# Two-layer hybrid trunk on one core: reordered turns, spatial mixes and routing, with unread TensorE products in TensorE's waits

## The edit

`keep_busy(key, b, n)` puts n products of 128 x 512, from a weight slot already filled, into a bank of PSUM whose contents nobody reads before it is overwritten: 6 and 8 in each of the first two turns, 5, 6 and 10 in the third. ACT's `block_parts` copies each half to `hT_hi` right after scaling it. The reduction of one `w_ada` chunk is done before, not after, the second `u` piece, and DVE finishes it before the next `w_ada` sum. ACT writes the `w_hi` of the out projection's third and fourth pieces earlier. In layer 1 the mask is written into `qz` during the dense layer, not at the second turn, and in layer 0 after the first `hT_lo`. In the third turn the transposes of tile 0's tokens come after the transposes of tile 1's `xn`, with ACT and DVE reordered to match.

```diff
--- before.py
+++ after.py
@@ -628,8 +628,7 @@
                         scale, bias = scale_bias(kc)
                         a = act.activation(hT[:, kc, cols], block_bank(first, b, 0)[:, block_cols(kc)], ACT.Identity, scale=scale, bias=bias)
                     a.then_inc(hTf_act, 1)
-                if split:
-                    for j in range(2):
+                    if split:
                         act.wait_ge(hTf_act, PARTS[n] + 2 * b + j + 1)
                         act.wait_ge(hTf_dve, PARTS[n] + 2 * b + j + 1)
                         act.activation(hT_hi[:, 4 * j:4 * j + 4, cols], hT[:, 4 * j:4 * j + 4, cols], ACT.Copy).then_inc(hT_hi_ready, 1)
@@ -771,7 +770,7 @@
                 for i in range(NT):
                     act.activation(u_sb[:, i, :], bank(U_FIRST + i), ACT.Gelu_apprx_tanh).then_inc(gelu_ready, 1)
                 input_parts(3 * L + 1, branch_gain(L), (mT_ps, 4 * L), MIX_T, parts=range(0, 2))
-                advance(("out", L, 1, 0))
+                advance(("out", L, 0, 1))
                 sq = squares(lambda i: (sgu[:, i, :], None))
                 act.wait_ge(sgu_raw, L + 1)
                 for i in range(NT):
@@ -779,9 +778,8 @@
                 act.wait_ge(rstd_ready, NT * (L * NR + SGU + 1))
                 for i in range(NT):
                     act.activation(sgu[:, i, :], sgu[:, i, :], ACT.Copy, scale=rstd[:, L * NR + SGU, i:i + 1]).then_inc(sgu_ready, 1)
-                advance(("out", L, 0, 1))
+                advance(("out", L, 1, 1))
                 input_parts(3 * L + 1, branch_gain(L), (mT_ps, 4 * L), MIX_T, parts=range(2, 4))
-                advance(("out", L, 1, 1))
                 if L == 0:
                     load_forget(1)
                     load_spatial(1)
@@ -821,8 +819,8 @@
             act.wait_ge(ada_done, len(ada_order))
             block_parts(5, 0, modulation(1, 1), 12, MIX_T[0], split=False)
             norm_squares(2, NR + POST_MIX, 1)
+            block_parts(5, 1, modulation(1, 1), 12, MIX_T[0], split=False)
             token_hi(0)
-            block_parts(5, 1, modulation(1, 1), 12, MIX_T[0], split=False)
             write_hi(act, main[1])
             token_hi(1)
             write_hi(act, main[2])
@@ -927,6 +925,15 @@
                     pool.wait_ge(ms_ready, NT * (request - 1) + i + n)
                     nc.gpsimd.tensor_tensor(rstd[:, request, tiles], ms[:, request, tiles], neg_half[:, tiles], ALU.pow).then_inc(rstd_ready, n)
 
+            def query_rows():
+
+                link(nc.gpsimd.memset(qz, 0.0))
+                for r in range(2):
+                    own = qz[:, r:H:2, :]
+                    a = nc.gpsimd.affine_select(out=own, in_=own, compare_op=ALU.not_equal, fill=-1.0, base=-r - 64 * (1 - r),
+                                                pattern=[[-2, H // 2], [0, T]], channel_multiplier=1)
+                a.then_inc(zeros, 1)
+
             def turn_inverses(request):
 
                 for i in range(NT):
@@ -940,14 +947,9 @@
                         pool.wait_ge(ss_ready, i + 1)
                         link(nc.gpsimd.tensor_scalar(ms[:, NORM_MIX, i:i + 1], ss[:, NORM_MIX, i:i + 1], 1.0 / D, EPS, ALU.mult, ALU.add))
                         nc.gpsimd.tensor_tensor(rstd[:, NORM_MIX, i:i + 1], ms[:, NORM_MIX, i:i + 1], neg_half[:, i:i + 1], ALU.pow).then_inc(rstd_ready, 1)
-                if L:
-                    pool.wait_ge(pv_ps, 2 * L)
-                link(nc.gpsimd.memset(qz, 0.0))
-                for r in range(2):
-                    own = qz[:, r:H:2, :]
-                    a = nc.gpsimd.affine_select(out=own, in_=own, compare_op=ALU.not_equal, fill=-1.0, base=-r - 64 * (1 - r),
-                                                pattern=[[-2, H // 2], [0, T]], channel_multiplier=1)
-                a.then_inc(zeros, 1)
+                if L == 0:
+                    pool.wait_ge(hT_lo_ready, 4)
+                    query_rows()
                 pool.wait_ge(gelu_ready, 4 * L + 1)
                 pool.wait_ge(wsp_landed, 16 * (L + 1))
 
@@ -957,6 +959,9 @@
                     inverse(L * NR + request)
                 turn_inverses(L * NR + POST_MIX)
                 if L == 0:
+                    pool.wait_ge(pv_ps, 2)
+                    pool.wait_ge(sil_ready, SD - 2)
+                    query_rows()
                     turn_inverses(POST_FFN)
 
             nc.gpsimd.iota(iota, pattern=[[1, T]], base=0, channel_multiplier=0, allow_small_or_imprecise_dtypes=True)
@@ -1208,8 +1213,8 @@
                     V.tensor_tensor(attn[:, i, :].rearrange("p (h d) -> p h d", h=H), bank(PV_FIRST + i).rearrange("p (h d) -> p h d", h=H),
                                     rsums[:, i, :].unsqueeze(2).to_broadcast([P, H, DH]), ALU.mult).then_inc(attn_raw, 1)
                 mean_square(L * NR + ATTN, AW)
+                finish(numbers[3] + 1)
                 advance(*out_ada[L][0], 1)
-                finish(numbers[3] + 1)
                 input_parts(3 * L + 1, branch_gain(L), (mT_ps, 4 * L), MIX_T, parts=range(0, 2))
 
                 dve.wait_ge(mix_ps, L + 1)
@@ -1263,9 +1268,9 @@
             renewed(NR + POST_MIX, 0, tmp, 2)
             normed(NR + POST_MIX, 0)
             weighted(NR + POST_MIX, 0, 1, y_mix, tmp)
+            renewed(NR + POST_MIX, 1, tmp, 2)
             dve.wait_ge(ada_done, len(ada_order))
             block_parts(5, 0, modulation(1, 1), 12, MIX_T[0], split=False)
-            renewed(NR + POST_MIX, 1, tmp, 2)
             normed(NR + POST_MIX, 1)
             block_parts(5, 1, modulation(1, 1), 12, MIX_T[0], split=False)
             token_lo(0)
@@ -1498,6 +1503,13 @@
                     l = product(dst, tokens(kc, b), (hi[:, k, :], lo[:, k, :]), kc == 0, kc == KC - 1)
                 return l
 
+            def keep_busy(key, b, n):
+
+                m = staged_at[key]
+                pe.wait_ge(hi_ready, m + 1)
+                for _ in range(n):
+                    mm(bank(b), w_hi[:, m % STAGED, 0:P], w_hi[:, m % STAGED, 0:HALF], start=True, stop=True)
+
             def block_entry(n, b):
                 return lambda kc: 4 * n + 2 * b + kc // 4 + 1
 
@@ -1574,7 +1586,9 @@
                         ada_reduce()
                     project("s", S_FIRST, 1, entry)
                 else:
+                    keep_busy(("in", 1, "s", 0), 3, 6)
                     block_transposed(2, 0, 0)
+                    keep_busy(("in", 1, "s", 0), 3, 8)
                     block_products(("in", 1, "s", 0), bank(S_FIRST), 0, block_entry(3, 0))
                     block_transposed(2, 1, 0)
                     block_products(("in", 1, "s", 1), bank(S_FIRST), 0, block_entry(3, 0))
@@ -1639,8 +1653,8 @@
                         for kb in range(qb + 1):
                             l = mm(dst, PT[:, 2 * h + kb if qb else 16 + h, :], v_sb[:, kb, h * DH:(h + 1) * DH], start=(kb == 0), stop=(kb == qb))
                     l.then_inc(pv_ps, 1)
+                ada_reduce()
                 project("u", U_FIRST, 1)
-                ada_reduce()
 
                 def branch_transposed(branch, src):
 
@@ -1682,7 +1696,9 @@
                 if L == 0:
                     pe.wait_ge(ada_done, nada[0])
                     first_three = (("gate", 0, 0), ("gate", 0, 1), ("up", 0, 0))
+                    keep_busy(("ffn", "gate", 0, 0), 5, 6)
                     block_transposed(1, 0, MIX_T[0])
+                    keep_busy(("ffn", "gate", 0, 0), 5, 8)
                     for b in range(NT):
                         for kind, s, h in first_three:
                             if (b, kind, h) == (0, "up", 0):
@@ -1726,17 +1742,29 @@
 
             pe.wait_ge(router_landed, 16)
             pe.wait_ge(ada_done, nada[0])
-            for i in range(NT):
-                block_transposed(3, i, MIX_T[0])
+
+            def routed_block(i):
+
                 pe.wait_ge(hTf_act, PARTS[5] + 2 * i + 2)
                 pe.wait_ge(hTf_dve, PARTS[5] + 2 * i + 2)
                 for k in range(KC):
                     l = mm(bank(2)[:, i * E:(i + 1) * E], hT[:, k, i * P:(i + 1) * P], w_r[:, k, :], start=(k == 0), stop=(k == KC - 1))
-                if i == NT - 1:
-                    l.then_inc(logit_ps, 1)
+                return l
+
+            def token_rows(i):
+
                 for k in range(KC):
                     l = nc.tensor.transpose(bank(4 * i, 2)[:, k * P:(k + 1) * P], hT[:, k, i * P:(i + 1) * P], ident[:, :])
                 l.then_inc(htok_ps, 1)
+
+            keep_busy(main[0], 5, 5)
+            block_transposed(3, 0, MIX_T[0])
+            keep_busy(main[0], 5, 6)
+            routed_block(0)
+            block_transposed(3, 1, MIX_T[0])
+            token_rows(0)
+            routed_block(1).then_inc(logit_ps, 1)
+            token_rows(1)
 
             pe.wait_ge(sel_ready, 1)
             pe.wait_ge(moe_consts, 1)
@@ -1745,6 +1773,7 @@
             mm(bank(2)[:, E:2 * E], tri_strict, sel[:, 1, :], start=False, stop=True)
```

(1 more changed line is left out.)

## The computation

```python
def token_mixer(h, w_in, ...):                      # per layer
    z = einsum('bsd,dc->bsc', h, w_in)              # columns: q, k, v, forget, u, s
    attn = forgetting_attention(q, k, v, log_f)     # causal softmax with a cumulative log gate
    uv = gelu(z[..., o4:])
    u, sv = uv[..., :512], layernorm_nobias(uv[..., 512:], g_v)
    sgu = u * (einsum('gts,bcsgd->bctgd', tril(w_spatial), sv) + b_spatial)   # the spatial mix
    merged = concatenate([rmsnorm(attn, g_out_attn), rmsnorm(sgu, g_out_sgu)], -1)
    return einsum('bsm,md->bsd', merged, w_out)

def reference(x, c, ...):
    c_act = silu(c)
    for l in range(2):
        mod = c_act @ w_ada[l] + b_ada[l]           # six modulation vectors
        h = rmsnorm(x, g_pre_mix[l]) * (1 + sc_m) + sh_m
        x = x + (1 + gt_m) * rmsnorm(token_mixer(h, ...), g_post_mix[l])
        h = rmsnorm(x, g_pre_ffn[l]) * (1 + sc_f) + sh_f
        y = swiglu(h, dense weights) if l == 0 else top-2-of-8 expert swiglu(h, ...)
        x = x + (1 + gt_f) * rmsnorm(y, g_post_ffn[l])
```

## Where the time went without the edit

| what | value |
|---|---|
| median of 3 runs | 1491.07 us (1491.03 to 1492.97) |
| profiled execution: its own time, its span | 1495.86 us, 1494.1 us |
| busy in the span: PE, DVE, ACT, POOL | 1428.9 us (96%), 1255.6 us (84%), 961.6 us (64%), 33.1 us (2%) |
| the chain that ended last: PE, DVE, ACT | 87%, 7%, 3% |
| PE busy from 545 us to the end (949.0 us) | 933.56 us, granted clock 0.99 |
| PE busy in the dense layer, 165 to 189 us | 24.00 of 24.00 us, granted clock 1.00 |
| one `w_lo` subtraction (DVE, line 401), one `w_hi` copy (ACT, line 395) | 2281 ns, 1909 ns in the mean |
| starts of consecutive 512-column products at full, at half clock | 0.23 us apart, 0.43 us apart |
| `xn` scaling of one tile (DVE, line 1061) in the second turn: tile 0, tile 1 | 0.75 us, 2.27 us |
| first turn: PE waits before the transposes of tile 0, before its first product (at 158.01 us) | 1.70 us, 2.97 us |
| first turn: the 24 products of the first two pieces of tile 0, to the transposes of tile 1 | 158.01 to 166.65 us |
| third turn: PE waits before the transposes of tile 0, before the logits of tile 0, before the gather | 1.17, 1.66, 1.56 us |
| third turn: logits of tile 0 and of tile 1 (16 products each), transposes of tile 0 and of tile 1 (8) | 2.56, 3.55 us; 1.07, 1.92 us |
| third turn: starts of consecutive gather products before and after 505.5 us | 0.21 us apart, 0.12 us apart |

### One profiled run, no edit

One profiled execution on the slowest core, in us unless ns is written; L12 is line 12 of the kernel. 1 busy time (PEld: TensorE's weight loads), 2 busy tenths in 40 slices (PEclk: granted clock), 3 DMA queues, 4 the chain that ended last, 5 costly groups with the idle time before them and its releaser, 6 DMA issues.

```text
span 1494.1 us, 17073 instructions
## 1 busy us (share of the span) xinstructions
PE 1428.9 (96%) x6877; PEld 1195.8 (80%) x6877; DVE 1255.6 (84%) x981; ACT 961.6 (64%) x812; POOL 33.1 (2%) x49
## 2 busy tenths in 40 slices
PE   4899899997998999999999999999999999999995
PEld 3887788886987788888888888888888888888884
DVE  6788687767688788998898898889899889889885
ACT  3565533435565577777777777767777767777773
POOL 2000000002000000000000000000000000000000
PEclk9999999999999799999999999999999999999997
DMA  9978587874676399999999999999999999999991
GB/s 346 327 272 265 182 304 281 287 256 168 221 266 225 114 360 375 373 369 367 362 335 362 379 364 366 380 331 362 366 374 356 377 364 338 371 362 370 363 382 64
DMA packets 211797, 473.78 MB, mean 317 GB/s; under 512 B 10832, under 2 KB 15096, under 8 KB 211712
## 3 DMA queue, kind: packets, MB, share of 16 engines
q1 hardware_dynamic: 205344, 468.83, 87.1%
q10 hardware_dynamic: 6368, 3.79, 0.9%
HBM read 471.54 MB, written 1.05 MB: 316 GB/s over the span
## 4 chain that ended last, share of the span: by engine, by line
PE 87%; DVE 7%; ACT 3%; issue 1%; DMA 1%; SPq 0%; POOL 0%; POOLq 0%; ACTq 0%; DVEq 0%
PE ps L1469 27%; PE ps L1471 26%; PE ps L1470 26%; DVE ada_acc L1003 2%; PE ps L1531 2%; DVE w_lo L401 2%; DMA raw<-in_w_in_dram 1%; ACT scratch L752 1%; ACT w_hi L395 1%; PE ps L1775 1%; PE ps L1776 1%; PE ps L1761 1%; PE ps L1618 1%; PE ps L1762 0%; PE ps L1440 0%
## 5 line engine op out<-in xcount | busy, mean ns | idle before, releaser
L401 DVE TENSOR_TENSOR w_lo<-raw,w_hi 128x2048 fp32r<-128x2048 f32 (+1 forms) x399 | 907.7, 2281 | 126.2 <-ACT w_hi L395 123.2
L395 ACT ACTIVATE w_hi<-raw 128x2048 fp32r<-128x2048 f32 (+1 forms) x399 | 760.8, 1909 | 217.6 <-PE ps L1471 201.4
L1469 PE MATMUL ps<-w_hi,hT_hi 128*128 128x512 f32 (+1 forms) x1248 | 492.2, 394 | 18.0 <-DVE hT_lo L1076 8.2
L1470 PE MATMUL ps<-w_lo,hT_hi 128*128 128x512 f32 (+1 forms) x1248 | 486.8, 390 | 0.0
L1471 PE MATMUL ps<-w_hi,hT_lo 128*128 128x512 f32 (+1 forms) x1248 | 486.5, 390 | 0.0
L1469 PEld LDWEIGHTS ps<-w_hi,hT_hi 128*128 128x128 f32 x1248 | 237.3, 190 | 69.0 <-issue 19.0
L1471 PEld LDWEIGHTS ps<-w_hi,hT_lo 128*128 128x128 f32 x1248 | 237.1, 190 | 49.4
L1470 PEld LDWEIGHTS ps<-w_lo,hT_hi 128*128 128x128 f32 x1248 | 237.6, 190 | 47.0
L1469 PE MATMUL ps<-w_hi,actT_hi 128*128 128x512 f32 x536 | 214.1, 399 | 0.0
L1471 PE MATMUL ps<-w_hi,actT_lo 128*128 128x512 f32 x536 | 209.3, 391 | 0.0
L1470 PE MATMUL ps<-w_lo,actT_hi 128*128 128x512 f32 x536 | 209.1, 390 | 0.0
(11 more groups left out here) (190 smaller groups left out, 809.9 us busy)
## 6 DMA issues: line engine op xcount, KB each, us to landing
raw<-in_w_gate_up_exp_dram SPq DMA_DIRECT2D x224, 1024.0 KB, 7.3
raw<-in_w_down_exp_dram SPq DMA_DIRECT2D x112, 1024.0 KB, 7.3
raw<-in_w_ada_dram SPq DMA_DIRECT2D x48, 1024.0 KB, 5.8
raw<-in_w_in_dram SPq DMA_DIRECT2D x20, 1024.0 KB, 6.2
raw<-in_w_gate_up_dense_dram SPq DMA_DIRECT2D x20, 1024.0 KB, 5.9
raw<-in_w_down_dense_dram SPq DMA_DIRECT2D x11, 1024.0 KB, 4.9
raw<-in_w_out_dram SPq DMA_DIRECT2D x8, 1024.0 KB, 5.5
raw<-in_w_gate_up_dense_dram SPq DMA_DIRECT2D x4, 512.0 KB, 3.6
```

The source lines that it names most:

```text
L395: act.activation(shaped(w_hi, m % STAGED, key), shaped(raw, slot, key), ACT.Copy).then_inc(hi_ready, 1)
L401: nc.vector.tensor_tensor(shaped(w_lo, m % STAGED, key), shaped(raw, n % RAW, key), shaped(w_hi, m % STAGED, key).bitcast(F32), ALU.subtra ...
L1469: mm(dst, s_hi, m_hi, start=start, stop=False, skip_group_check=True)
L1470: mm(dst, s_hi, m_lo, start=False, stop=False, skip_group_check=True)
```

## Expected

PE's chain of waits in the dense layer and experts was taken as the bound, so earlier savings arrive whole: 5.0 + 3.5 + 2.8 + 3.5 = 14.8 us, and 1491.1 - 14.8 = 1476.3 us. Predicted 1476 us, range 1471 to 1483.

## Timing with the edit

The kernel now needs 0.58% less time.

The changed kernel took 1484.36 us (median of 5 runs, 1484.0 to 1487.48) where the kernel before, measured beside it, took 1492.92 us (1491.03 to 1495.47). The ratio is 0.9942, with a 95% interval of 0.9931 to 0.9954: 8.6 us or 0.58% faster. The prediction wanted 14.8 us, 1.7 times as much.

A forecast was written before the change was run, and what follows sets the result against it.

The forecast's parts named there:

- the price of the turns: First, second and third turns: savings of 3.5, 2.8 and 3.5 us, said to arrive whole at the end.
- Spatial mixes: Mixes of both layers: earlier reduction, finish and `w_hi` remove PE's waits for `w_ada` chunks and `w_lo`, saving 5.0 us.
- the forecast for the chunk's waits: Spatial mixes: PE's waits for the finish of a `w_ada` chunk, 1.6 us in layer 0 and 2.0 in layer 1, go.
- First turn: First turn: fillers fit in the waits and keep the clock up, 3.0 us; earlier `hT_hi` about 0.5 us; 3.5 us.
- Moving the mask: Second turn: with POOL's mask moved away, DVE's scaling and `w_lo` get shorter, saving 2.4 us.
- Unread products in the second turn: Second turn: DVE sets its end and the slow clock was hidden; no cost counted for fillers there.
- Third turn: Third turn: full clock speeds logits, transposes, position products and gather, less 0.8 us for the last ten fillers; 3.5 us taken.
- both cases: Third turn: 4.7 us saved if the clock holds, about 2.7 us lost if it doesn't, ten fillers then taking 4.3 us.
- The base: Whole kernel: the time before the change, 1491.1 us, from which the predicted saving of 14.8 us was subtracted.

## Review

### Why the prediction was wrong: a saving of 15 us, of which 8.6 came

The main cause of the gain is the reordering around the spatial mixes. Alone on the kernel before it made the kernel 6.7 us faster (ratio 0.9955, interval 0.9942 to 0.9968), of the 8.6 us of the whole change. Everything else together, the products of `keep_busy` that nobody reads in three turns, the mask's new place and the turns' new order, was worth about 2 us by the difference of the two, whose intervals overlap, where the prediction had counted 9.8 us (3.5 us for each of the first and third turns, 2.8 us for the second). The direction was right. The step that failed is the price of the turns: a faster clock and a faster VectorE were counted at full length, and what they run into next was not.

- **Spatial mixes: 5.0 us predicted, 7.3 and 7.7 us by the two traces of the changed kernel.** The prediction removed TensorE's waits for a finished `w_ada` chunk (1.6 and 2.0 us) and for the third out piece's `w_lo` (0.7 and 0.8 us). These waits went, and in the first trace the stage became 3.7 and 3.6 us shorter, from 33.93 to 30.25 us and from 33.84 to 30.26 us. About 1.5 us in each layer came behind `sgu`'s transposes, where the waits for `w_lo` had been, twice their length; what the rest is was not traced. The 2.1 us ahead of them came about otherwise than predicted. Behind the mix TensorE now waits 1.2 and 1.6 us for the `hT_lo` of the first out products, which leaves little of the chunk's wait. But in the kernel before, the granted clock fell to 0.50 behind that wait in both layers, and in the changed kernel it stayed at 1.00 (as it did in both layers of all six traces with this reordering). With the unread products alone, which keep the wait for the chunk, the clock happened to hold in layer 0: `sgu`'s transposes came 12.71 us after `attn`'s, against 14.36 us before and 12.27 us with the reordering alone. By these single traces the clock gave about 1.6 us there and the shorter wait 0.4 us. So the forecast for the chunk's waits (1.6 and 2.0 us, 2.1 and 2.1 us measured) came near by luck: it missed a new wait and a gain in clock, which nearly make up for one another.

- **First turn: 3.5 us predicted, 1.2 us measured** (35.20 to 34.01, 33.99, 33.93 and 33.83 us in four traces). The clock did hold: the 12 first products ran 0.23 us apart instead of 0.43. But 1.7 us of it became a new wait, for the `w_lo` of the second piece. VectorE makes it after it has added tile 1 to `x`; before, the slow products outlasted it. The failed step was to price a faster TensorE by its own products and not by the next operand it needs. With the unread products alone a wait for `w_lo` showed up at the same place (0.9 us), and without any of them it was gone, so it comes with the faster clock.

- **Moving the mask: 2.4 us predicted, none that the time shows.** VectorE's scaling in the second turn fell from 2.27 to 0.75 us, as forecast. Without the unread products the turn took 31.34 us, where with the mixes' reordering alone it took 33.78 us: 2.4 us, of the 2.8 us predicted for the mask and the earlier `hT_hi` together. In the dense layer, though, the same GpSimd work stretched two groups of VectorE's sums from 0.48 and 5.48 us to 1.47 and 6.85 us, and TensorE waited 1.63 us for the `w_lo` behind them; the stage grew from 167.59 to 169.43 us. With the mask put back the dense layer took 167.46 us, the second turn 34.24 us, and the kernel kept the ratio of 0.9942 (interval 0.9930 to 0.9955). The prediction looked only at the place that the mask left. The Trainium skill, in "SBUF — State Buffer", section "Who interferes with whom", says that GpSimd and VectorE share one pair of ports as an exclusive lock, which the loser waits for. The trace of the kernel before agrees for the scaling: it began at 365.64 us, GpSimd's memset ran to 367.37 us, and the scaling ended 0.54 us after that, at 367.91 us.

- **Unread products in the second turn: counted as harmless, cost 0.9 to 2.1 us.** The prediction said that the slow clock was hidden here, and it was: without them the turn took 31.34 and 31.30 us. With them it took 32.22 and 33.41 us. The first tile's products ended early at full clock, TensorE then stood 3.16 us instead of 1.63 us before tile 1's transposes, and the granted clock of the next 3 us was 0.55 instead of 1.00. The slow stretch had moved from a hidden place to one that the end waits for.

- **Third turn: 3.5 us predicted, by the traces 2.9 us once, 0.7 us once and minus 0.3 us once** (23.23, 25.43 and 26.39 us with all the unread products, the 25.43 us with the mask put back; 26.09 us before). In all three the clock fell in spite of them: near 478 us in the first logits and near 483 us behind the second in two executions of one program, and with the mask put back in the transposes behind the first. In the trace of 23.23 us the last ten then ran mostly at half clock, 3.9 us instead of the 2.3 us that were counted, and held the gather up by 2.2 us after its input was ready. The prediction saw both cases, 4.7 us and a loss of 2.7 us, and took 3.5 us; neither was seen. What decides when the clock falls isn't known: the code is the same. The Trainium skill, in "TensorE: Matmul & The Clock Gate", section "What's actually happening", says of the start of a kernel that the same kernel can show different numbers of slow products from run to run. The two traces of one program show the like in the middle of a kernel.

- **The base.** The saving was subtracted from 1491.07 us. The kernel before took 1492.92 us beside the changed one and had a median of 1494.45 us over 17 further runs. Of the 8.1 us by which the time lies above the 1476.3 us of the sum, 6.2 us are missing saving and 1.9 us are this base. Stages that the change doesn't touch vary by themselves: from the first expert product to the end 985.5 to 988.3 us in eight traces, and the stretch between the forget products and `attn`'s transposes of layer 0 took 58.62 us once and 57.0 us in the others.

The sum by the means of the two traces of the changed kernel, against the one trace before, is 7.5 (mixes) + 1.2 (first turn) - 1.8 (dense layer) + 0.9 (second turn) + 1.3 (third turn) = 9.1 us, beside 8.6 us measured. Without any unread product the changed kernel was still 7.2 us faster than before (ratio 0.9952), so they add about 1.5 us, by a difference of two ratios whose intervals overlap. Whether fewer of them are better is not settled: without those of the second turn and the last ten the medians were 1.2 us lower (1484.25 and 1485.48 us), but the ratios were 0.9948 and 0.9946. Which part of the mixes' reordering gave how much was not measured either, as its parts were never run one by one.

### What to carry to other kernels

A wait in an engine's own order (a small result finished too late, an operand prepared too late) is worth looking for; here removing such waits gave most of the gain. Its length is not its price, though. Look for the wait that comes next, which took back most of the 1.6 and 2.0 us here, and for the clock behind it, whose fall cost about 1.6 us in the one layer where the traces can tell the two apart. A faster clock is worth only the distance to the next operand, so read when that operand came before. Unread products belong, if anywhere, where the work behind them is on the critical path, and fewer of them than the wait holds at half clock; the traces point to this, but no run shows it as time. When work moves off a critical stretch, look at what runs in its new place: GpSimd's mask cost VectorE there what it had cost before.

### What was not expected of the hardware

Products that kept TensorE busy before one wait moved the clock's fall to the next: 0.55 instead of 1.00 behind a stand of 3.16 us instead of 1.63 us. Behind one and the same wait of 1.6 us the clock fell to 0.50 in one trace and stayed at 1.00 in another (the mix of layer 0, in the kernel before and with the unread products alone). Once fallen, it did not come back at once with work: in the third turn's second trace it fell in the first logits, behind a stand of 1.88 us, and over 478 to 484 us, with TensorE busy 5.83 us out of 6, the granted clock was 0.53. GpSimd's mask (4.3 us in the dense layer, 6.2 us in the second turn) slowed also VectorE's sums of a streamed weight with its accumulator, by 1.4 us over seven of them.
